# Gathering and transposing the sample rows of four experts at a time

### Which function is being tuned?

```python
def ec_moe(h, w_router, w_gate, w_up, w_down):
    ...
    cap = EC_CAPACITY_FACTOR * n_tok // N_EXPERTS   # 128 for the prompt, 32 for the sample
    aff = jax.nn.softmax((hf @ w_router).astype(jnp.float32), axis=-1)
    vals, idx = lax.top_k(aff.T, cap)
    xe = hf[idx]
    g = jnp.einsum('ecd,edf->ecf', xe, w_gate)        # 1024 x 1024 for each expert
    u = jnp.einsum('ecd,edf->ecf', xe, w_up)
    ye = jnp.einsum('ecf,efd->ecd', jax.nn.silu(g) * u, w_down)
    ye = ye * vals[..., None].astype(ye.dtype)
    out = jnp.zeros_like(hf).at[idx.reshape(-1)].add(ye.reshape(-1, D))
    return out.reshape(B, S, D)
```

### What does the change do?

One indirect DMA now gathers the 4 x 32 sample rows of four experts into 128 partitions of `xs`, which has two buffers. TensorE transposes them as full 128x128 blocks (`turn_four`), ScalarE copies them into `xst`, a buffer for the sample rows of all 16 experts (`x_four`), and VectorE copies the 32 columns of each expert from there to `xt` (`place`). Of the four rounds, the first stands ahead of the first piece of expert 0 and the others after its pieces 1, 3 and 5. The prompt rows alone are transposed for each expert, in two groups of four blocks. In the choice of rows, VectorE orders the lists so that one column of `rows_s4` holds the rows of four experts.

```diff
-                ch.link(dve.tensor_copy(rows_f[:], rows[:]))
+                dve.tensor_copy(rows_f[0:E], rows[0:E])
+                ch.link(dve.tensor_copy(rows_f[32:G].rearrange("e (a t) -> e a t", a=4), over(rows[32:G, 0:CAP_S], 4)))
...
+                for j in range(4):
+                    quad = slice(j * CAP_S, (j + 1) * CAP_S)
+                    dve.tensor_scalar(io["rows_s4"][quad], ps_i[quad, 32:G].rearrange("p (r a) -> p r a", a=4)[:, :, j], float(PROMPT), None, ALU.add)
...
-        xp, xs = sb("xp", [P, D]), sb("xs", [CAP_S, D])
+        xp, xs = sb("xp", [P, D]), sb("xs", [P, 2, D])
+        xst = sb("xst", [P, KD, E, CAP_S])
...
+        def chunk(e, g):
+
+            return g if isinstance(e, int) and e == 0 else e * 2 + 8 + g
...
                 def gather(e):
-                    pool.wait_ge(x_turned, e * 4)
-                    pool.sem_inc(held, 1)
-                    nc.gpsimd.tensor_copy(ip_g[:], io["rows"][:, 0, bass.ds(e, 1)])
-                    nc.gpsimd.tensor_copy(is_g[0:CAP_S], io["rows"][0:CAP_S, 1, bass.ds(e, 1)]).then_inc(g_rows, 1)
+                    if not isinstance(e, int) or e:
+                        pool.wait_ge(x_turned, 2 if isinstance(e, int) and e == 1 else e * 2 + 8)
+                        pool.sem_inc(held, 1)
+                    nc.gpsimd.tensor_copy(ip_g[:], io["rows"][:, 0, bass.ds(e, 1)]).then_inc(g_rows, 1)
                     pool.wait_ge(g_rows, e + 1)
                     pool.sem_inc(held, 1)
                     nc.gpsimd.indirect_dma_start(xp[:], None, io["h"], bass.IndirectOffsetOnAxis(ap=ip_g[:, 0:1], axis=0)).then_inc(gathered, 16)
-                    nc.gpsimd.indirect_dma_start(xs[:], None, io["h"], bass.IndirectOffsetOnAxis(ap=is_g[0:CAP_S, 0:1], axis=0)).then_inc(gathered, 16)
+
+                def gather_four(r):
+
+                    if r >= 2:
+                        pool.wait_ge(x_turned, 2 * r)
+                    nc.gpsimd.indirect_dma_start(xs[:, r % 2, :], None, io["h"], bass.IndirectOffsetOnAxis(ap=io["rows_s4"][:, r:r + 1], axis=0)).then_inc(io["gathered_s"][r % 2], 16)
...
                 gather(0)
+                gather_four(0)
+                gather_four(1)
                 def body(e, first, more):
                     if more:
                         gather(e + 1)
+                    if first:
+                        gather_four(2)
+                        gather_four(3)
...
                 def x_part(e, g):
-                    act.wait_ge(x_turned, e * 4 + g + 1)
-                    act.activation(xt[:, 2 * g:2 * g + 2, :], ps_x[:, g % 2, 0:B2 * SLOTS].rearrange("p (k t) -> p k t", k=B2), ACT.Copy).then_inc(xt_done, 1)
+                    act.wait_ge(x_turned, chunk(e, g) + 1)
+                    act.activation(xt[:, 4 * g:4 * g + 4, 0:P], ps_x[:, g, :].rearrange("p (k t) -> p k t", k=4), ACT.Copy).then_inc(xt_done, 1)
...
+                def x_four(r):
+
+                    for g in range(2):
+                        act.wait_ge(x_turned, 2 + 2 * r + g + 1)
+                        act.activation(xst[:, 4 * g:4 * g + 4, 4 * r:4 * r + 4, :].rearrange("p k e t -> p k (e t)"),
+                                       ps_x[:, g, :].rearrange("p (k t) -> p k t", k=4), ACT.Copy).then_inc(xt_done, 1)
...
+                            if first and s:
+                                x_four(s // 2)
...
-                                x_part(e + 1, 2 * q)
-                                x_part(e + 1, 2 * q + 1)
+                                x_part(e + 1, q)
...
+                def place(e, need):
+
+                    if need:
+                        dve.wait_ge(xt_done, need)
+                    dve.tensor_copy(xt[:, :, P:SLOTS], xst[:, :, bass.ds(e, 1), :].squeeze(2)).then_inc(xs_placed, 1)
+
+                place(0, 4)
...
+                    if more:
+                        place(e + 1, 10 if first else 0)
...
                 def turn_x(e, g):
                     if g == 0:
-                        pe.wait_ge(gathered, (layer * E + e) * 32 + 32)
-
-                    if not isinstance(e, int) or e or g >= 2:
-                        pe.wait_ge(xt_done, e * 4 + g - 1)
-                    for k in range(B2):
-                        c = slice((2 * g + k) * P, (2 * g + k + 1) * P)
-                        pe.transpose(ps_x[:, g % 2, k * SLOTS:k * SLOTS + P], xp[:, c], io["ident"][:])
-                        mm = pe.transpose(ps_x[:, g % 2, k * SLOTS + P:(k + 1) * SLOTS], xs[:, c], io["ident"][0:CAP_S, 0:CAP_S])
+                        pe.wait_ge(gathered, (layer * E + e) * 16 + 16)
+                    if not isinstance(e, int) or e:
+                        pe.wait_ge(xt_done, chunk(e, g) - 1)
+                    for k in range(4):
+                        c = slice((4 * g + k) * P, (4 * g + k + 1) * P)
+                        mm = pe.transpose(ps_x[:, g, k * P:(k + 1) * P], xp[:, c], io["ident"][:])
                     mm.then_inc(x_turned, 1)
+
+                def turn_four(r):
+
+                    pe.wait_ge(io["gathered_s"][r % 2], layer * 32 + 16 * (r // 2) + 16)
+                    for g in range(2):
+                        pe.wait_ge(xt_done, 2 + 2 * r + g - 1)
+                        for k in range(4):
+                            c = slice((4 * g + k) * P, (4 * g + k + 1) * P)
+                            mm = pe.transpose(ps_x[:, g, k * P:(k + 1) * P], xs[:, r % 2, c], io["ident"][:])
+                        mm.then_inc(x_turned, 1)
...
-                for g in range(4):
+                for g in range(2):
                     turn_x(0, g)
+                turn_four(0)
...
-                            pe.wait_ge(xt_done, e * 4 + 4)
+                            pe.wait_ge(xt_done, chunk(e, 1) + 1)
+                            pe.wait_ge(xs_placed, e + 1)
...
+                        if first and s in (1, 3, 5):
+                            turn_four((s + 1) // 2)
                         if more and s in (8, 9):
-                            turn_x(e + 1, 2 * (s - 8))
-                            turn_x(e + 1, 2 * (s - 8) + 1)
+                            turn_x(e + 1, s - 8)
```

More of the change, by code:

```diff
@@ L1224, in stage_experts @@
         yp, ys = sb("yp", [P, D]), sb("ys", [CAP_S, D])
-        ip_g, is_g, ip_s, is_s = (sb(n, [P, 1], U32) for n in ("ip_g", "is_g", "ip_s", "is_s"))
+        ip_g, ip_s, is_s = (sb(n, [P, 1], U32) for n in ("ip_g", "ip_s", "is_s"))
         ps_w = ctx.enter_context(nc.psum_tensor("e_ps_w", [P, 4, BANK], F32))
@@ L1235, in stage_experts @@
         gathered, scattered, held = io["gathered"], io["scattered"], io["held"]
-        x_turned, xt_done = sem_("x_turned"), sem_("xt_done")
+        x_turned, xt_done, xs_placed = sem_("x_turned"), sem_("xt_done"), sem_("xs_placed")
         silu_done, hid_done = sem_("silu_done"), sem_("hid_done")
@@ L1321, in split @@
                     act.activation(g_hi[:, n * GK:(n + 1) * GK, :], g_raw[:, n % 2], ACT.Copy).then_inc(g_hi_done, 1)
-                for g in range(4):
+                for g in range(2):
                     x_part(0, g)
+                x_four(0)
                 def body(e, first, more):
@@ L1604, in encoder @@
         rows = ctx.enter_context(nc.sbuf_tensor("rows", [P, 2, E], U32))
+        rows_s4 = ctx.enter_context(nc.sbuf_tensor("rows_s4", [P, E // 4], U32))
         start_loaded = ctx.enter_context(nc.semaphore("start_loaded"))
@@ L1608, in encoder @@
         io.update(own)
-        io.update(ident=ident, logits=logits, vals=vals, rows=rows, eps=small[:, 4:5], lam_init=small[:, 0:2], lam_rest=small[:, 2:4])
+        io["gathered_s"] = [ctx.enter_context(nc.semaphore(f"gathered_s{b}")) for b in range(2)]
+        io.update(ident=ident, logits=logits, vals=vals, rows=rows, rows_s4=rows_s4, eps=small[:, 4:5], lam_init=small[:, 0:2], lam_rest=small[:, 2:4])
         with nc.Block() as block:
```

### What did one profiled run look like?

The page is one execution under the profiler, slowest core; times in us unless marked ns, Lnnn a source line. Parts: engine busy times, 40 slices in busy tenths (PEclk is TensorE's granted clock), DMA queues, the critical chain, the costliest instruction groups (busy, mean ns, idle before and its releaser), DMA issues. The chain is left out here.

```text
span 4417.6 us, 62566 instructions
## 1 busy us (share of the span) xinstructions
PE 4010.8 (91%) x23812; PEld 3525.3 (80%) x23812; DVE 1454.2 (33%) x2818; ACT 1082.8 (25%) x2072; POOL 181.2 (4%) x274
## 2 busy tenths in 40 slices
PE   5997969989799999997969979699887999999979
PEld 4886748776699999997758867478757999999977
DVE  4555653345300000001455556433452000000013
ACT  3224433423100000001432244344221000000014
POOL 0000000000001111110000000000000100011100
PEclk9997966689899999998989978666988999999989
DMA  5211020022687778775341110100217777777843
GB/s 174 65 57 45 19 55 16 27 87 84 210 244 243 242 244 247 243 242 166 110 135 65 59 44 18 40 31 27 101 69 246 240 238 243 242 242 242 248 147 111
DMA packets 552885, 619.35 MB, mean 140 GB/s; under 512 B 27760, under 2 KB 515312, under 8 KB 552688
## 3 DMA queue, kind: packets, MB, share of 16 engines
q1 hardware_dynamic: 540480, 575.87, 40.6%
q0 software_dynamic: 12288, 41.95, 4.2%
HBM read 541.73 MB, written 81.26 MB: 141 GB/s over the span
## 5 line engine op out<-in xcount | busy, mean ns | idle before, releaser
L1425 PE MATMUL e_ps_w<-e_xt,e_w 128*128 128x160 f32 x8192 | 1126.9, 300 | 1.2 <-ACT e_xt L1317 1.2
L1425 PEld LDWEIGHTS e_ps_w<-e_xt,e_w 128*128 128x128 f32 x8192 | 1118.4, 191 | 2.2 <-issue 1.4
L1425 PE MATMUL e_ps_w<-e_hid,e_w 128*128 128x160 f32 x4096 | 580.2, 300 | 0.0
L1425 PEld LDWEIGHTS e_ps_w<-e_hid,e_w 128*128 128x128 f32 x4096 | 560.8, 190 | 2.0
L1369 DVE TENSOR_TENSOR e_hid<-e_ps_w,e_gate 128x320 f32<-128x320 f32 x128 | 63.0, 492 | 930.0 <-PE e_ps_w L1425 930.0
L107 PE MATMUL p_ps_mm<-p_w_hi,p_ht_hi 128*128 128x512 f32 (+1 forms) x800 | 308.0, 385 | 32.6 <-DVE p_w_lo L307 20.2
L1356 DVE TENSOR_SCALAR e_yp<-e_ps_y,vals 128x256 f32<-128x256 f32 x128 | 61.9, 484 | 735.8 <-PE e_ps_y L1401 735.8
L109 PE MATMUL p_ps_mm<-p_w_hi,p_ht_lo 128*128 128x512 f32 (+1 forms) x800 | 299.7, 375 | 0.0
L108 PE MATMUL p_ps_mm<-p_w_lo,p_ht_hi 128*128 128x512 f32 (+1 forms) x800 | 299.2, 374 | 0.0
L1333 ACT ACTIVATE e_gate<-e_ps_w 128x320 f32<-128x320 f32 x128 | 55.9, 437 | 923.7 <-PE e_ps_w L1425 923.7
L107 PE MATMUL d_ps_s<-d_k_hi,d_q_hi 64*128 64x512 f32 (+1 forms) x288 | 142.3, 505 | 93.1 <-DVE d_q_lo L557 78.3
(11 more groups left out here) (191 smaller groups left out, 5453.0 us busy)
## 6 DMA issues: line engine op xcount, KB each, us to landing
e_w<-in_w_gate_e SPq DMA_DIRECT2D x128, 1024.0 KB, 5.2
e_w<-in_w_up_e SPq DMA_DIRECT2D x128, 1024.0 KB, 6.5
e_w<-in_w_down_e SPq DMA_DIRECT2D x128, 1024.0 KB, 5.3
p_w_raw<-in_w_in SPq DMA_DIRECT2D x18, 1024.0 KB, 5.4
qkT<-p_qk_st SPq DMA_DIRECT2D x60, 256.0 KB, 2.3
p_x<-y SPq DMA_DIRECT2D x20, 512.0 KB, 3.6
m_x<-y SPq DMA_DIRECT2D x20, 512.0 KB, 4.0
y<-m_x SPq DMA_DIRECT2D x20, 512.0 KB, 2.6
```

Of the source, the lines that this page charges most:

```text
L1425: mm = pe.matmul(ps_w[:, s % 4, m * SLOTS:(m + 1) * SLOTS], w[:, s % RING, k, m * P:(m + 1) * P], (xt if s < 8 else hid)[:, k, :], start=k ...
```

### How fast was the old version?

| | |
|---|---|
| time, median of 3 | 4413.96 us |
| span of the profiled execution | 4417.6 us |
| PE busy | 4010.8 us (91%) |
| DVE busy | 1454.2 us (33%) |
| ACT busy | 1082.8 us (25%) |
| POOL busy | 181.2 us (4%) |
| matmuls of the experts, L1425 | 1126.9 us and 580.2 us, mean 300 ns |
| transposes of prompt rows, L1390, x256 | 272/327/477 ns (min/median/max) |
| transposes of sample rows, L1391, x256 | 242/244/311 ns |
| moved by q1, the queue of the weights among others | 575.87 MB |

### What happened to the run time?

The kernel now needs 1.6% less time.

The changed kernel took 4340.75 us (median, 4332.28 to 4346.99, 4 runs) against 4413.28 us before in the same series; the ratio is 0.9837, with a 95% interval of 0.9802 to 0.9872. The prediction was 4353 us.

A forecast was written before the change was run, and what follows sets the result against it. The prediction took TensorE to set the time in the expert stage. It summed 74 us removed, less 5 us for rounds, 8 us at the start and 1 us for lists, to 60 us less: 4353 us, range 4336 to 4374 us.

The forecast's parts named there:

- main mechanism: Expert stage: TensorE is busy without a gap and sets the time, so whatever leaves its stream comes off the end.
- rounds of four experts: Within expert 0: three added rounds of 8 full transposes, 6 x 0.88 = 5 us added over both layers.
- start of the stage: Start of each expert stage: 1 MB more gathered, about 3 us, and two copies; about 4 us added a layer, 8 us in all.
- saving inside the loop: Expert loop: 8 prompt transposes take 0.88 us instead of 3.34 us, 2.46 us less; 30 x 2.46 = 74 us removed.
- half-way outcome: Expert loop: prompt transposes keep a pitch near 0.26 us even alone; 1.3 us saved per expert, about 4390 us.
- finer row lists: Choice of rows: the finer lists add 1 us in the sum.
- strongest way to a slower kernel: Expert stage: 235 GB/s is the weight stream's most, savings become waits for `e_w`, the added 14 us remain; about 4428 us.

### Why the prediction held, and where its sum was off

The forecast was 4353 us, in a range of 4336 to 4374 us; the changed kernel took 4340.75 us in its first series (4413.28 us before, ratio 0.9837). In a second series the same kernel took 4311.23 us, below that range (4410.08 us before, ratio 0.9803). The direction held, and so did the main mechanism: what leaves TensorE's stream comes off the end. Two terms of the sum were mis-sized, both too pessimistic, and one was missing. The traces show 82.1 us saved in the expert stages, not the 60 us of the sum; taken from 4413.28 us that would be 4331 us, 5 us below the range. That the first median lay inside it owes something to chance in code that the change does not touch.

**Main cause.** The kernel is faster because TensorE, which is busy without a gap in the expert stage, no longer alternates between transposes of 128-row and of 32-row blocks. Eight mixed transposes took 1.67 us of its stream; four prompt blocks alone take 0.44 us. Each change between the two kinds of block cost about 0.13 us. With the alternation left in place and only the sample block made 128 rows high, with zeros, the kernel took 4351.0 us instead of 4410.08 us, and its expert stages were 58.7 us shorter, of the 82.1 us that the whole change brings there. With the same blocks in another order, four prompt and then four sample, it took 4372.06 us, with stages 48.7 us shorter.

The rest, 23.4 us, is put down to the number of transposes, 16 before and 8 after for an expert (30 x 8 x 0.11 = 26 us, less the rounds of four experts, 6 x 0.88 = 5 us), and to the start of the stage; this split is a sum from distances in the traces, and no run isolates it.

The 32-row transposes also move 32 columns instead of 128. That the height and not this number costs at a change is not shown by a run of its own; in the kernel before, full-height matmuls that move 16 columns took 0.11 us each between others of 512 and of 128 columns, while a 64-row matmul in front of a 128-row one took 0.32 us instead of 0.23 us.

The Trainium skill, "TensorEngine Tiling (Array Packing)", section "Key Properties", says: "Changing tiling mode (not just tile) drains the TensorE". The 32-row sample blocks, at 0.13 us for each change, fit that if they run in a mode of their own, which no view here names. The transposes of the results alternate between blocks of 128 and of 32 columns at full height and follow each other at 0.11 us; whether their mode changes is not shown either.

**The saving inside the loop**, predicted as 30 x 2.46 = 74 us from the pace of the transposes of the results, was the right reading, and a little small. The half-way outcome, that prompt transposes stay 0.26 us apart even when alone, fell: they are 0.11 us apart. From one expert to the next the distance fell from 57.42 to 54.80 us, by 2.62 us, which is 30 x 2.62 = 78.6 us. The sum had left out what the alternation cost its neighbours: the 32 matmuls of the weight piece behind it took 4.45 us instead of 4.35 us, and the first transpose of the results behind it 0.17 us instead of 0.11 us.

**The rounds of four experts inside expert 0** were predicted as 5 us, and cost 3 x 0.88 us a layer: right.

**The start of the stage** was the step that failed. It was to cost 4 us a layer, most of it the 3 us that 1 MB of added gathers would take, and the finer row lists 0.5 us a layer more. Together they gave time back. From the transposes of the lists to the first matmul of the experts it took 17.8 us before and 16.0 us after in layer 0:

- From the transposes of the lists to the issue of the first gather: 2.9 us before, 3.5 us after. VectorE takes 0.66 us for four more copies there, and ahead of this stretch 0.2 us more for a second conversion. So the finer lists cost 0.9 us of VectorE's time, more than the 0.5 us foreseen.
- From that issue to the first transpose: 9.0 us before, 7.6 us after. The prediction charged the bytes of the added gathers to the path, but the path ends at the gather that is waited for. Before, TensorE waited for both gathers, and the second, issued 1.5 us behind the first, landed 7.5 us after its own issue. Now it waits for the prompt rows alone, 7.6 us after their issue, though 1 MB more is asked for behind them. What is asked for ahead of a gather does count: with the first 2 MB of weights asked for later, the prompt rows came after 4.4 us. No run takes only the added gathers away.
- From the first transpose to the last copy by ScalarE: 5.3 us before, 3.8 us after, as 16 transposes of full height take less than 16 mixed ones.
- From there to the first matmul: 0.6 us before, 1.1 us after, with the added copy by VectorE.

**The clock of the first matmuls** was in no term. The first 256 matmuls took 36.6 us before and, without the three rounds between them, 34.8 us after. Before, TensorE was granted 0.50 (1.2 GHz) for the first 1.8 us of them and 0.66 on average over the next 2.5 us; after, 1.00 (2.4 GHz) from the first one. Layer 0 then adds up: 39.3 us in the loop, 1.8 us at the start, 1.7 us by the clock, less 2.6 us for the rounds, is 40.2 us of the 41.1 us measured. Of the other 0.9 us, 0.7 us lie between the last transposes of the results and the embedding; their cause is open.

**The strongest way to a slower kernel**, that 235 GB/s is all that the weight stream sustains, fell: the stages ran at 250 and 253 GB/s, and TensorE never waited for a weight piece.

**The gap between 82.1 us in the stages and 72.5 us in the medians** is put down to code that the change does not touch; only one execution of each series has a trace. The sliding-window attention of layer 1 took 225.5 us before, 251.4 us in the first profile of the changed kernel and 217.5 us in the second, at granted clocks of 0.69, 0.60 and 0.72. The expert stages repeated within 0.4 us. The second series came out at 0.9803 and the first at 0.9837; 82.1 us would be 0.9814. What sets the granted clock of the attention stretches stays open.

### What carries over to other kernels?

Read the cost of a small TensorE instruction as the distance to the start of the next one, and compare it with a uniform run of the same operation in the same trace: 0.42 us for a pair against 0.22 us showed here what mixing block heights cost. If a short block must be transposed among full ones, pad it to full height (59 us less in the stages here) or put the short ones together (49 us less), before thinking of doing fewer. When a change adds transfers at a start, ask first which transfer is waited for: here the 2 MB issued ahead of it cost 3.2 us, and no cost showed for the 1 MB issued behind it.

### What did the runs show of the hardware that was not expected?

A transpose of a 32-row block, which moves 32 columns, costs less than one of a 128-row block, which moves 128, when its neighbours are of its own kind (0.07 us against 0.11 us). What made it dear in the kernel before was the change, 0.13 us each way.

The clock rose behind transposes alone. In the changed kernel, after 10.7 us of idle time, 16 transposes of full height within 3.8 us had a granted clock of 0.53; it was 1.00 in the 1.1 us of idle time behind them, and for the matmuls from the first one:

```profile
1117.90:1121.70 3.80, 3.77 (x16) 3.06 (x16) 0.00 (x0) 1.79 (x3) 0.82 (x2) 0.53 0.97 347
1121.70:1122.80 1.10, 0.00 (x0) 0.03 (x1) 0.30 (x1) 1.05 (x2) 0.80 (x2) 1.00 1.06 367
```

The same was seen in the kernel with the sample blocks made 128 rows high (16 transposes in 3.7 us at 0.50, then matmuls at 1.00). After 16 full transposes and 5.2 us of waiting for weights, the matmuls started at 0.50; after the 16 mixed ones, in 5.2 us, also at 0.50. The windows over the first 1.8 us of matmuls (for the kernel before also the next 2.5 us), in the kernel before, the changed one, and the changed one with its first weights asked for later:

```profile
1147.69:1149.50 1.81, 1.81 (x7) 1.81 (x8) 0.00 (x0) 1.16 (x1) 0.98 (x1) 0.50 1.09 349
1149.50:1152.00 2.50, 2.50 (x14) 2.50 (x13) 0.00 (x0) 0.00 (x0) 1.16 (x3) 0.66 1.09 379
```

```profile
1122.80:1124.60 1.80, 1.80 (x13) 1.80 (x14) 0.00 (x0) 0.83 (x1) 0.48 (x1) 1.00 1.09 364
```

```profile
1133.60:1135.40 1.80, 1.79 (x7) 1.79 (x8) 0.00 (x0) 0.00 (x0) 0.00 (x0) 0.50 1.01 383
```

The third number from the end is the granted clock: 7 matmuls fit into the 1.8 us at 0.50, and 13 at 1.00.
